# Gate groups on TensorE in pairs behind every other up slab

**Profile.** How to read it: one execution, slowest core, us unless ns; L and a number is a source line. 1 busy time by engine, 2 the same in 40 slices (tenths; PEclk the granted TensorE clock), 3 DMA queues, 4 the chain that set the end, 5 groups by cost and what they waited for, 6 DMA issues and landing times.

```text
span 2216.2 us, 45729 instructions
## 1 busy us (share of the span) xinstructions
PE 2176.6 (98%) x15517; PEld 1963.3 (89%) x15517; DVE 1684.8 (76%) x3908; ACT 1315.2 (59%) x3002; POOL 1010.9 (46%) x820
## 2 busy tenths in 40 slices
PE   8989999999999999999999999999999999999999
PEld 8879799999999877888888989999999998788887
DVE  7866489979999856666656656999799996566666
ACT  6444475557777555555566545645777765555555
POOL 6764447987777600000043344689877773000000
PEclk9999999999999999999999999999999999999999
DMA  7548554554444665555546584545544447555554
GB/s 262 161 150 329 195 175 160 171 171 159 156 153 153 227 200 180 189 184 186 189 164 181 195 348 143 166 167 171 170 154 153 155 151 256 181 188 187 184 188 134
DMA packets 112422, 409.32 MB, mean 185 GB/s; under 512 B 16553, under 2 KB 18769, under 8 KB 107089
## 3 DMA queue, kind: packets, MB, share of 16 engines
q1 hardware_dynamic: 107744, 391.45, 52.6%
q0 software_dynamic: 4528, 15.86, 2.2%
HBM read 397.11 MB, written 10.14 MB: 184 GB/s over the span
## 4 chain that ended last, share of the span: by engine, by line
PE 62%; DVE 16%; POOL 7%; issue 4%; ACT 3%; DMA 1%; POOLq 0%; ACTq 0%; DVEq 0%
PE banks L2706 10%; PE banks L2707 10%; PE banks L2708 10%; DVE one_hot_gates L2456 7%; POOL slab_ring_lo L2148 6%; PE banks L2199 6%; PE banks L2200 5%; PE banks L2201 5%; PE banks L294 3%; PE banks L295 3%; PE banks L296 3%; DVE slab_ring_lo L270 2%; DVE expert_activations L2473 2%; PE banks L2221 1%; DVE expert_activations L2464 1%
## 5 line engine op out<-in xcount | busy, mean ns | idle before, releaser
L2148 POOL TENSOR_TENSOR slab_ring_lo<-slab_ring,u_hi 128x512 fp32r<-128x512 f32 x504 | 662.8, 1339 | 167.9 <-ACT u_hi L2253 166.9
L2199 PE MATMUL banks<-operand_hi,u_hi 128*128 128x264 f32 x2016 | 584.9, 290 | 1.6 <-POOL slab_ring_lo L2148 1.6
L2201 PE MATMUL banks<-operand_hi,slab_ring_lo 128*128 128x264 f32 x2048 | 583.4, 285 | 0.0
L2200 PE MATMUL banks<-operand_lo,u_hi 128*128 128x264 f32 x2016 | 573.5, 284 | 0.0
L270 POOL TENSOR_TENSOR slab_ring_lo<-slab_ring,slab_hi 128x512 fp32r<-128x512 f32 x162 | 215.7, 1336 | 604.7 <-ACT slab_hi L260 603.8
L2650 DVE TENSOR_TENSOR operand_lo<-slab_ring,operand_hi 128x512 fp32r<-128x512 f32 x508 | 350.0, 691 | 127.5 <-ACT operand_hi L2610 124.0
L2706 PE MATMUL banks<-operand_hi,w_hi 128*128 128x512 f32 x1000 | 398.3, 398 | 2.2 <-DVE w_lo L2646 2.1
L2707 PE MATMUL banks<-operand_hi,w_lo 128*128 128x512 f32 x1000 | 396.3, 396 | 0.0
L2708 PE MATMUL banks<-operand_lo,w_hi 128*128 128x512 f32 x1000 | 396.3, 396 | 0.0
L2253 ACT ACTIVATE u_hi<-slab_ring 128x512 fp32r<-128x512 f32 x504 | 317.5, 631 | 117.8 <-PE banks L2201 115.9
L2201 PEld LDWEIGHTS banks<-operand_hi,slab_ring_lo 128*128 128x128 f32 x2048 | 385.5, 188 | 0.0
(11 more groups left out here) (443 smaller groups left out, 3787.0 us busy)
## 6 DMA issues: line engine op xcount, KB each, us to landing
slab_ring<-in_u SPq DMA_DIRECT2D x256, 512.0 KB, 3.3
slab_ring<-in_v SPq DMA_DIRECT2D x256, 512.0 KB, 4.3
slab_ring<-in_proj SPq DMA_DIRECT2D x144, 512.0 KB, 3.6
cache_k_T<-in_cache_k SPq DMA_DIRECT2D x16, 1024.0 KB, 8.8
cache_v<-in_cache_v SPq DMA_DIRECT2D x16, 1024.0 KB, 11.4
memory_T<-in_mem POOLq DMA_DIRECT2D x2, 1024.0 KB, 6.2
sample_state<-in_state POOLq DMA_DIRECT2D x8, 256.0 KB, 4.4
out_mem_k_out<-mem_k_T SPq DMA_DIRECT2D x16, 128.0 KB, 3.2
```

Of the source, the lines that this page charges most:

```text
L2148: nc.gpsimd.tensor_tensor(step.ring_lo[:, s, g * HC:(g + 1) * HC, :], step.slab(s)[:, g * HC:(g + 1) * HC, :], part[:, buf].bitcast(F32), ...
L2199: nc.tensor.matmul(bank, part[:, buf, k, :], xh[:, c, :], start=(c == 0), stop=False)
L2200: nc.tensor.matmul(bank, part[:, buf, k, :], xl[:, c, :], start=False, stop=False)
L2201: last = nc.tensor.matmul(bank, step.ring_lo[:, s, c, :], xh[:, c, :], start=False, stop=(c == DC - 1))
```

**Starting point.**

| | before |
|---|---|
| median of 3 runs | 2214.39 us (2213.85 to 2216.89) |
| profiled execution, its own time | 2217.97 us |
| its span | 2216.2 us |
| TensorE matmuls busy | 2176.6 us (98%) |
| VectorE busy | 1684.8 us (76%) |
| ScalarE busy | 1315.2 us (59%) |
| GpSimd busy | 1010.9 us (46%) |
| TensorE clock granted | 0.998 of full |

**Computes.**

```python
h = jax.nn.gelu(jnp.einsum('td,ted->te', xb, u_tab[eidx]).astype(F32))
w = (gates * h).astype(xb.dtype)
return jnp.einsum('te,ted->td', w, v_tab[eidx])
```

**Modification.** For an even group TensorE now does that group and the next one behind the same slab, and nothing behind the slab of the odd one. The two other engines keep their programs: ScalarE still stores and VectorE still applies one group behind its own slab, and the number of matmuls, buffers and semaphores is the same.

```diff
@@ in peer_up, the program of TensorE
                 for g in groups_after(n):
-                    gates(g)
+                    if g % 2 == 0:
+                        gates(g)
+                        gates(g + 1)
```

**Forecast.** It took TensorE to bound the gate-group stretch early and VectorE late. Each layer loses 3.2 us at the end and gains 1.0: 2 x (3.2 - 1.0) = about 4.4 us slower, 2218.5 us, range 2212.5 to 2222.5.

**Outcome.** Change in run time: +0.56%.

| | before | after |
|---|---|---|
| median of 4 runs | 2215.64 us (2213.85 to 2217.00) | 2230.07 us (2229.75 to 2231.40) |
| ratio | | 1.0056, 95% interval 1.0044 to 1.0069 |
| profiled execution, its own time | 2217.97 us | 2229.98 us |
| its span | 2216.2 us | 2228.2 us |
| TensorE matmuls busy | 2176.6 us | 2170.9 us |

The account below looks back on a forecast made before the run.

Parts of the forecast that it names:

- Who sets the pace: Stretch with gate groups: both engines close to full, TensorE the limit early, VectorE late (busy 59.8 of 60 us).
- The price of a switch: TensorE between up product and gate matmuls: about 0.09 us a group, 5.8 us for 64 if TensorE limited everywhere.
- One slab more behind the last handover: End of each layer's gate groups: after the last one-hots TensorE still has one slab and one group, 3.2 us.
- VectorE's last one-hots: End of each layer's gate groups: they come about 1 us earlier, bounded by VectorE's early idle time, 1.6 of 60.
- a chance that the lengthening might shrink: VectorE's multiplications less stretched beside GpSimd's subtractions: last one-hots 4 us earlier a layer, 2211 us; faster had 0.12.

**Why the prediction had the direction and missed the size.**

The prediction said slower by 4.4 us, with a range up to 2222.5 us, and gave "slower" and "within 0.2%" the same chance. From the median of then, 2214.39 us, the sum gives 2218.8, and it put down 2218.5. The kernel took 2230.07 us against 2215.64, 14.4 us more in the medians and 12.0 us between the profiled executions.

**Main cause.** In the second half of the gate groups VectorE, which makes the one-hot rows that TensorE's gate products read, is the limit. Pairs ask for them earlier, and TensorE waits for them 10.0 us in each layer where it waited 1.6. Going less often from up products to gate products and back, a switch for short, gives part of these 8.4 us back (3.1 us a layer where TensorE never waited), and the stretch from the first gate product to the first matmul of the down stage grew from 252.6 to 258.4 us, 5.8 us in each layer. With VectorE relieved (one input of its multiplication of gated columns in PSUM) the same pairs make one weight load wait 0.2 us a layer, and the kernel is faster with them than without: 2206.16 against 2213.18 us.

**Who sets the pace: right.** The prediction had TensorE as the limit early and VectorE late. With pairs in the first half alone that stretch became 1.5 us shorter in each layer (2214.64 us for the kernel, ratio 0.9983); pairs all the way lost.

**The price of a switch: right.** It said 0.09 us, from the distance of two groups, a slab without a group and a group's eight matmuls. Where TensorE is the limit throughout, 32 switches less gave 3.1 us, about 0.096 each.

**One slab more behind the last handover: nearly right in size, wrong as a single charge.** The last handover is VectorE's last one-hots releasing TensorE's last gate group. The prediction put 3.2 us at the end of each layer: one up slab (2.90 us) and one more group, less a switch. From the last handover to the down stage the traces have 18.01 us before and 20.93 after, 2.92 more: the slab alone. No group comes on top, since these one-hots are those of group 63, the second of the last pair, and group 62 was done before them. And with only the last pair taken apart, 1.3 us a layer came back and not 2.9 (257.1 us from the first gate product to the down stage): the pair before it had become the last handover.

**VectorE's last one-hots: the step that failed.** The prediction let them come 1.0 us earlier in each layer, since a faster TensorE would fill VectorE's early idle time. Measured from its first one-hots, the last ones came 2.9 us later (245.1 against 242.2 us). So a layer lost 2.92 + 2.9 = 5.8 us where the prediction had 3.2 - 1.0 = 2.2; the error of 3.9 us is in this term, that of 0.3 in the slab. An early gain did come, but not out of idle time: VectorE was 1.75 us ahead at its multiplication of 144 gated columns. TensorE, busy throughout, set that pace, and VectorE could follow since its multiplications up to there took 17.1 us instead of 20.2; its idle time grew from 1.05 to 2.14 us. Then it lost 4.6 us up to the one on 240 columns, and all of that is its multiplications: 20.4 us against 15.7. One that began 0.3 to 0.4 us into a subtraction of GpSimd took 1.1 to 1.2 us, where one beside no subtraction took 0.35. With pairs in the first half alone the late ones took 15.8 us, so it is the late pairs that lengthen them. The prediction named such a change only as a chance that the lengthening might shrink, and let VectorE's work stay the same otherwise. The trace of before had a warning: in it the multiplication on 160 columns took 0.30 us and the next, on 164, took 1.09.

The Trainium skill, page "SBUF — State Buffer", section "Who interferes with whom", says that a VectorE instruction with two SBUF inputs contends with a GpSimd instruction that reads SBUF, and that one with at most one SBUF input, outside the 2-port modes, does not. The traces agree: 591 ns on average with both inputs in SBUF, 296 ns with one in PSUM.

What stays argued: why the meeting recurs in most late pairs. The trace after the change shows that TensorE's wait ends with VectorE's one-hots and that the multiplication behind them starts 0.3 to 0.4 us into a subtraction, at 685.84 and again at 693.98 us. That the wait itself holds GpSimd in this phase was not tested apart.

**What to carry to other kernels.**

Batching on a consumer is not free merely because its engine does the same work: it asks for its input earlier, so look at the producer in the stretch where the producer is the limit, and count each handover there, not only the last. Where a producer's instruction has a wide spread of durations that its size does not explain (here 0.30 us on 160 columns and 1.09 on 164), its load can depend on who runs beside it, and a change of order can move it by more than the saving. A sum over the stage can hide this: these multiplications took 43.4 us a layer before and after, but 4.7 us more where their engine was the limit. To tell whether batching is bad or only badly placed, relieve the producer and run with and without: here the sign turned, from 14.4 us slower to 7.0 us faster.

**What the runs showed of the hardware.**

A float32 multiplication on VectorE, both inputs in SBUF, took 0.35 us on 200 columns when GpSimd was free at its start; in the same stretch one that began 0.3 to 0.4 us into a subtraction on GpSimd took 1.1 to 1.2 us and ended about 0.2 us behind it. With one input in PSUM the average over 4 to 256 columns fell from 591 to 296 ns, and the kernel without pairs became 0.24% faster (ratio 0.9976, 0.9966 to 0.9986). Going from float32 up products to float16 gate products and back cost TensorE about 0.096 us.
